# Two fused steps for each layer norm behind the output projection, and the routing logits of a tile inside a later tile's projection

## The chip, the cores and the metric

The kernel runs on one core of a Trainium2 chip. The metric is the device time of one execution in microseconds (us). The core has a matrix engine (TensorE, PE in the rows, with its weight loads as PEld), a vector engine (VectorE, DVE), a scalar engine (ScalarE, ACT), a general engine (GpSimd, POOL) and a queue engine (SyncE, SP) that issues most of the transfers. Each engine works through its own list in order, and semaphores tie the lists together. Matrix results go to PSUM, which has eight banks here used as `ps`; everything else lies in on-chip memory, `mem`.

## What is computed

One layer of a decoder trunk for 512 prompt tokens and 8 sample tokens (520 rows of 1024 values). The part that matters here stands behind the mixing branches:

```python
    mix = merged @ p['w_o']
    x = layer_norm(ALPHA * x + g1 * mix, p['ln1_g'], p['ln1_b'])
    hf = modulate(x, sh2, sc2).reshape(B * T, D_MODEL)
    ...
def layer_norm(x, g, b):
    return (_ln(x) * g.astype(F32) + b.astype(F32)).astype(x.dtype)
def modulate(x, shift, scale):
    return (_ln(x) * (1.0 + scale.astype(F32)) + shift.astype(F32)).astype(x.dtype)
    ...
    grp_logits = (h @ w_grp + b_grp).astype(F32)
    ...
    exp_logits = (h @ w_exp + b_exp).astype(F32).reshape(N, N_GROUPS, EXP_PER_GROUP)
```

The logits (4 groups and 32 experts for each token) choose two experts for each token. The tokens are gathered into blocks, each block goes through its expert, and a last layer norm ends the layer.

## The kernel before, in words

The kernel is written by hand, engine by engine. The stage that the change touches lies at 672 to 769 us of 1358.6.

**Tiles.** The 520 rows are five tiles, worked in the order `ORDER = (4, 0, 1, 2, 3)`: first the tile of 8 sample rows, then four tiles of 128 rows. Below they are called by their place p = 0 to 4 in this order.

**Jobs and places in PSUM.** TensorE's work before the experts is a list of jobs (`plan_jobs`, L88). Job number n writes to the pair of banks n mod 3 (`slot_banks`, L469), so there are three places. `start(job)` makes TensorE wait until the reader of the job three numbers earlier has given that place back (`slot_free0` to `slot_free2`), and `done` counts the job as finished (`job_done`). For each tile there are three jobs: `wo`, the projection by `w_o` (two halves of 512 columns with eight matmuls each in the program, L1848; L1843 for the small tile); `ht`, the transposes of the normed tile (L1824); and `lg`, the logits (L1830). By their numbers all `wo` of p = 1 to 4 share place 2, the `ht` of p = 0 to 3 share place 0, and the `lg` of p = 0 to 3 share place 1 with the `wo` of p = 0. `ht` of p = 4 is in place 2 and `lg` of p = 4 in place 0.

**Who frees a place.** The `wo` place is freed by VectorE's first step on the tile, which reads it (L1363). The `ht` place is freed by ScalarE's copy to `hfT` (L1015). The `lg` place is freed by `add_route_bias` (L1343, its add is L1348) on VectorE, which stands in VectorE's list behind the whole work on a tile: in tile p it is called for tile p - 1.

**VectorE's work on a tile** (L1353 to L1382): multiply the projection by g1 (L1363), add ALPHA times x (L1366), statistics in two halves (L1083, L1084, L1085), add epsilon (L1086) and ask ScalarE for the root (L1010), reciprocal (L1089), subtract the mean and multiply by 1/sigma (L1092), multiply by the gain (L1369), add the bias (L1370); then the same statistics again, L1092, multiply by the scale (L1378) and add the shift (L1379), which writes `hf` in the order that the transposes want, with a stride of 128 elements between values that follow one another. `hf_ready` then lets TensorE transpose and SyncE store the tile to `hf_scratch`.

**What follows the stage.** With all logits there, VectorE and TensorE work out the plan of the expert blocks (L1386 to L1497). GpSimd gathers the rows, and the loop over the blocks starts. Weights of experts 0, 1 and 2 are loaded ahead: expert 0 at 670 us, the first two parts of expert 1 when the last `wo` is done (L612, L613), one part of expert 2 when the last logits are done (L621). Each later load waits for TensorE to finish a block that used its buffers (L636, L637). So no load of a fourth expert is issued before blocks run.

Of the kernel before, what the change touches and what calls it, by code (L numbers as in the profile page):

```python
# [24 lines left out]
ALU = mybir.AluOpType  # L25
# [10 lines left out]
ORDER = (4, 0, 1, 2, 3)  # L36
# [26 lines left out]
LN_EPS = 1e-5  # L63
# [24 lines left out]
def plan_jobs():  # L88

    jobs = [("pack", 0)] + [("xt", i) for i in range(TILES)] + [("modT", 0)]  # L90
    for g in range(2):
        for c in range(4 * g, 4 * g + 4):
            jobs.append(("rx", c))
            if c % 2:
                jobs.append(("mod", LATE_MOD[("rx", c)]))
        for c in range(4 * g, 4 * g + 4):
            jobs += [("ry", c), ("ra", c), ("ri", c)]
            if c % 2:
                jobs.append(("mod", LATE_MOD[("ry", c)]))
    jobs += [("qk", c) for c in range(8)] + [("al", 0)] + [("la", c) for c in range(HEADS)]  # L100
    for g in range(2):
        jobs += [("vs", g), ("v", 2 * g), ("v", 2 * g + 1)]
    jobs += [("kt", i) for i in range(4)]
    for n in range(NCH):
        jobs += [("ds", n), ("gg", n), ("os", n)]
    for c in range(4):
        jobs.append(("ga", c))
        if c:
            jobs.append(("ot", c - 1))
    jobs += [("pa", 0), ("ot", 3), ("pa", 1), ("ot", 4), ("pa", 2), ("pa", 3)]  # L110
    for a, b, g in (("ga", "pa", 1), ("gb", "pb", 0), ("gb", "pb", 1)):
        jobs += [(a, c) for c in range(4 * g, 4 * g + 4)] + [(b, c) for c in range(4 * g, 4 * g + 4)]
    jobs += [("rlT", 0), ("hlT", 0)]
    for p in range(TILES):
        jobs.append(("wo", ORDER[p]))
        if p >= 1:
            jobs += [("ht", ORDER[p - 1]), ("lg", ORDER[p - 1])]
    jobs += [("ht", ORDER[4]), ("lg", ORDER[4]), ("rk", 0), ("table", 0), ("plan", 0)]
    return jobs

# [32 lines left out]
def build(nc, t, outs):  # L154
# [6 lines left out]
    with ExitStack() as ctx:  # L161
# [59 lines left out]
        lnp = area(GE, 2, D)  # L221
# [55 lines left out]
        mv = keep(4)  # L277
# [59 lines left out]
        plan = area(U + 5516, 3 * NBLK + 4).bitcast(I32)  # L337
# [28 lines left out]
        rstd_q = sem("rstd_q")  # L366
        rstd_a = sem("rstd_a")
# [97 lines left out]
        def rows(i):  # L465

            return P if i < 4 else NS
# [602 lines left out]
        def _(v):  # L1070
            steps = [0]

            def link(ins):

                steps[0] += 1
                ins.then_inc(dve_step, 1)
                v.wait_ge(dve_step, steps[0])

            roots = [2]

            def layer_stats(x, r, ask, answer):

                link(v.bn_stats(stats[0:r, 0, :], x[:, 0:512]))  # L1083
                link(v.bn_stats(stats[0:r, 1, :], x[:, 512:1024]))  # L1084
                link(v.bn_aggr(mv[0:r, 0:2], stats[0:r].rearrange("p a b -> p (a b)")))  # L1085
                v.tensor_scalar_add(mv[0:r, 1:2], mv[0:r, 1:2], LN_EPS).then_inc(ask, 1)  # L1086
                roots[0] += 1
                v.wait_ge(answer, roots[0])
                link(v.reciprocal(mv[0:r, 3:4], mv[0:r, 2:3]))  # L1089

            def normalise(out, x, r):
                return v.tensor_scalar(out, x, mv[0:r, 0:1], mv[0:r, 3:4], ALU.subtract, ALU.mult)  # L1092

            def x_stats(i):
# [241 lines left out]
            def modvec(k, i):  # L1337

                if k == 3:
                    return g2b if i < 4 else g2s[0:NS, :]  # L1340
                return bc[:, k, :] if i < 4 else mod_s[0:NS, k, :]

            def add_route_bias(i):  # L1343
                r = rows(i)
                await_job(v, ("lg", i))
                if i == 4:
                    v.wait_ge(iotas, 1)
                link(v.tensor_tensor(LG[0:r, i, :], slot_banks(("lg", i))[0:r, 0, 0:NG + NE], route_b[0:r, :], ALU.add))  # L1348
                v.sem_inc(freed(("lg", i)), 1)
# [3 lines left out]
            for p, i in enumerate(ORDER):  # L1353
                r = rows(i)
                u = lt[0:r, :]
                uh = u.rearrange("p (h n) -> p h n", h=2)
                x = x_tok[0:r, i, :]
                if i == 4:
                    v.wait_ge(mix_ready, 4)
                    link(v.tensor_tensor(u, u, modvec(0, i), ALU.mult))  # L1360
                else:
                    await_job(v, ("wo", i))
                    link(v.tensor_tensor(uh, slot_banks(("wo", i))[0:r], modvec(0, i).rearrange("p (h n) -> p h n", h=2),  # L1363
                                         ALU.mult))
                    v.sem_inc(freed(("wo", i)), 1)
                link(v.scalar_tensor_tensor(u, x, ALPHA, u, ALU.mult, ALU.add))  # L1366
                layer_stats(u, r, rstd_q, rstd_a)
                link(normalise(u, u, r))
                link(v.tensor_tensor(u, u, lnp[0:r, 0, :], ALU.mult))  # L1369
                link(v.tensor_tensor(x, u, lnp[0:r, 1, :], ALU.add))  # L1370
                layer_stats(x, r, rstd_q, rstd_a)
                if p >= 2:
                    v.wait_ge(hf_out[p % 2], 16 * (p // 2))
                    await_job(v, ("ht", ORDER[p - 2]))
                h = hf[p % 2][0:r, :].rearrange("t (k p) -> t p k", k=KD)
                by_k = lambda a: a.rearrange("t (p k) -> t p k", k=KD)
                link(normalise(u, x, r))
                link(v.tensor_tensor(u, u, modvec(2, i), ALU.mult))  # L1378
                link(v.tensor_tensor(h, by_k(u), by_k(modvec(1, i)), ALU.add))  # L1379
                v.sem_inc(hf_ready, 1)  # L1380
                if p >= 1:
                    add_route_bias(ORDER[p - 1])  # L1382
            add_route_bias(ORDER[4])

# [47 lines left out]
            rk = slot_banks(("rk", 0))[:, :, 0:TILES * NE].rearrange("p h (t e) -> p h t e", e=NE)  # L1433
# [131 lines left out]
        def _(pe):  # L1565
# [6 lines left out]
            def done(ins):  # L1572
                ins.then_inc(job_done, 1)
# [29 lines left out]
            out = start(("pack", 0))  # L1603
# [53 lines left out]
            out = start(("modT", 0))  # L1657
# [11 lines left out]
            for g in range(2):  # L1669
                w = weight_tile()  # L1670
                for c in range(4 * g, 4 * g + 4):
                    if c == 0:
                        out = start(("rx", 0))
# [8 lines left out]
                for c in range(4 * g, 4 * g + 4):  # L1682
# [6 lines left out]
                    for job, gate in (("ra", bd[0]), ("ri", bd[1])):  # L1689
                        out = start((job, c))  # L1690
# [13 lines left out]
            for c in range(HEADS):  # L1704
                out = start(("la", c))
# [5 lines left out]
            for g in range(2):  # L1711
                w = weight_tile()
                out = start(("vs", g))
# [5 lines left out]
                for j in range(2 * g, 2 * g + 2):  # L1719
                    out = start(("v", j))  # L1720
# [8 lines left out]
            for i in range(4):  # L1729
                out = start(("kt", i))  # L1730
# [6 lines left out]
            for n in range(NCH):  # L1737
# [8 lines left out]
                out = start(("ds", n))  # L1746
# [13 lines left out]
                for pair_of in range(2):  # L1760
                    for own in (True, False):
                        for odd in range(2):
                            h = 2 * pair_of + odd
# [11 lines left out]
                out = start(("os", n))  # L1775
# [36 lines left out]
            for job, src, m in (("rlT", rl, 11), ("hlT", hl, 9)):  # L1812
                out = start((job, 0))
# [1 line left out]
                    ins = pe.transpose(out[0:m, k // 4, (k % 4) * P:(k % 4 + 1) * P], src[:, k, :], ident[:])  # L1815
                done(ins)

            def route(p):
                i = ORDER[p]
                r = rows(i)  # L1820
                pe.wait_ge(hf_ready, p + 1)
                out = start(("ht", i))
                for k in range(KD):
                    ins = pe.transpose(out[:, k // 4, (k % 4) * P:(k % 4) * P + r], hf[p % 2][0:r, k * P:(k + 1) * P],  # L1824
                                       ident[0:r, 0:r])
                done(ins)
                pe.wait_ge(hfT_ready, p + 1)
                out = start(("lg", i))
                for k in range(KD):
                    ins = pe.matmul(out[0:r, 0, 0:NG + NE], hfT[p % 2][:, k, 0:r], route_w[:, k, :],  # L1830
                                    start=(k == 0), stop=(k == KD - 1))
                done(ins)
# [3 lines left out]
            for p, i in enumerate(ORDER):  # L1836
                r = rows(i)
                out = start(("wo", i))
                if i == 4:

                    for k in range(KD):
                        for g in range(4):
                            ins = pe.matmul(out[32 * g:32 * g + NS, 0, 0:256], Z[:, k, T:NT],  # L1843
                                            wo[g // 2][:, k, (g % 2) * 256:(g % 2 + 1) * 256],
                                            start=(k == 0), stop=(k == KD - 1))
                for h in range(2 if i < 4 else 0):
                    for k in range(KD):
                        ins = pe.matmul(out[0:r, h, :], Z[:, k, i * P:i * P + r], wo[h][:, k, :],  # L1848
                                        start=(k == 0), stop=(k == KD - 1))
                done(ins)  # L1850
                if p >= 1:
                    route(p - 1)
            route(4)

            pe.wait_ge(m_ready, 1)
            out = start(("rk", 0))
# [6 lines left out]
            out = start(("table", 0))  # L1863
            for n in range(2 * TILES):
                r = rows(n // 2)
# [7 lines left out]
            out = start(("plan", 0))  # L1873
# [142 lines left out]
```

## Time and profile before

| | us |
|---|---|
| median of 3 runs | 1359.31 (1359.17 to 1361.44) |
| the profiled execution | 1360.33 |
| its span, first to last instruction | 1358.6 |
| TensorE busy, matmuls | 1080.5 (80%) |
| VectorE busy | 360.0 (26%) |
| ScalarE busy | 235.7 (17%) |
| GpSimd busy | 136.1 (10%) |
| mean granted TensorE clock | 0.897 of 2.4 GHz |

### The profile page before, as it was taken

What the parts mean: (1) busy time and instruction counts of PE and PEld (TensorE: products, weight loads), DVE (VectorE), ACT (ScalarE), POOL (GpSimd) and SP (SyncE); (2) the same over time, 40 slices, a digit from 0 to 9 for tenths busy, and PEclk for the clock granted to TensorE, in tenths of its full rate; (3) what the DMA queues carried; (4) which work ended last, traced back from release to release, by engine and by line L of the source; (5) the groups of instructions that cost most, each with busy time, mean ns of one, the idle gap of its engine ahead of it and who ended that gap; (6) DMA issues with size and microseconds to landing.
All of it is one profiled execution on the core that took longest, in us unless ns stands there. A gap on an engine that the chain in (4) does not pass through costs nothing.

```text
span 1358.6 us, 22923 instructions
## 1 busy us (share of the span) xinstructions
PE 1080.5 (80%) x8654; PEld 738.0 (54%) x8655; DVE 360.0 (26%) x691; ACT 235.7 (17%) x436; POOL 136.1 (10%) x250
## 2 busy tenths in 40 slices
PE   5899989999999999999989337878886555465752
PEld 2787878645666888888744223545553233232420
DVE  3326270061454110010287640000110000000018
ACT  2356380220112300000100100111110000000010
POOL 0100000000000010000000021323332111112200
PEclk9999999899899999999999567989998777777876
DMA  9753531212444211512320835999999999999831
GB/s 368 223 182 130 186 125 63 84 62 96 133 148 160 98 66 62 201 62 82 131 119 31 324 138 218 382 425 412 416 421 422 425 424 424 424 424 424 353 132 63
DMA packets 70237, 307.83 MB, mean 227 GB/s; under 512 B 8974, under 2 KB 17727, under 8 KB 52100
## 3 DMA queue, kind: packets, MB, share of 16 engines
q1 hardware_dynamic: 64778, 296.08, 55.4%
q0 software_dynamic: 5296, 10.70, 2.3%
q8 instruction: 41, 0.67, 0.2%
q10 hardware_dynamic: 108, 0.26, 0.1%
q14 instruction: 14, 0.11, 0.0%
HBM read 295.60 MB, written 15.54 MB: 229 GB/s over the span
## 4 chain that ended last, share of the span: by engine, by line
PE 62%; DMA 19%; DVE 7%; issue 5%; SPq 4%; ACT 2%; DVEq 0%; ACTq 0%; POOLq 0%; POOL 0%
PE ps L1591 32%; DMA mem<-in_we_up 17%; PE ps L1891 10%; PE ps L1900 4%; PE ps L1724 4%; PE ps L1848 3%; SPq L502 2%; PE ps L1748 1%; PE ps L1883 1%; SPq L516 1%; PE ps L1950 1%; DMA mem<-in_w_mod 1%; PE ps L1830 1%; PE ps L1769 1%; PE ps L1766 1%
## 5 line engine op out<-in xcount | busy, mean ns | idle before, releaser
L1591 PE MATMUL ps<-mem 128*128 128x260 f32 (+1 forms) x2080 | 469.6, 386 | 8.0 <-ACTq L901 3.8
L1591 PEld LDWEIGHTS ps<-mem 128*128 128x128 f32 (+1 forms) x2080 | 391.6, 190 | 81.7 <-issue 15.2
L1891 PE MATMUL ps<-mem 128*32 128x256 f32 x3008 | 213.2, 446 | 150.4 <-DMA mem<-in_we_up 115.4
L1891 PEld LDWEIGHTS ps<-mem 128*32 128x32 f32 x3008 | 124.2, 128 | 223.1 <-issue 193.6
L1513 DVE TENSOR_TENSOR mem<-mem,ps 64x256 f32<-64x256 f32 x47 | 19.9, 423 | 391.1 <-ACT mem L1042 391.1
L1900 PE MATMUL ps<-mem 128*32 128x256 f32 x1504 | 92.6, 387 | 6.6 <-issue 6.2
L774 POOL DMA_INDIRECT pair_scratch<-mem x47 | 47.8, 1017 | 344.9 <-DVE mem L1506 335.8
L1042 ACT ACTIVATE mem<-ps 64x256 f32<-64x256 f32 x47 | 17.6, 375 | 349.6 <-PE ps L1891 349.6
L1900 PEld LDWEIGHTS ps<-mem 128*32 128x32 f32 x1504 | 44.9, 111 | 39.8 <-issue 16.4
L1848 PE MATMUL ps<-mem 128*128 128x512 f32 x128 | 59.3, 624 | 0.0
L1724 PE MATMUL ps<-mem 128*128 128x512 f32 x128 | 56.4, 601 | 0.0
L747 POOL DMA_INDIRECT mem<-hf_scratch,mem x49 | 51.4, 1050 | 41.8 <-POOL mem L784 39.9
L970 ACT ACTIVATE mem<-ps,mem 128x520 f32<-128x520 f32 x16 | 11.1, 694 | 179.8 <-PE ps L1591 179.8
L1848 PEld LDWEIGHTS ps<-mem 128*128 128x128 f32 x128 | 25.2, 200 | 31.3 <-issue 31.3
L1724 PEld LDWEIGHTS ps<-mem 128*128 128x128 f32 x128 | 24.5, 193 | 30.9 <-issue 30.9
L1506 DVE COPY mem<-ps 128x256 f32<-128x256 f32 x47 | 20.0, 425 | 76.5 <-PE ps L1900 76.5
L1329 DVE TENSOR_TENSOR mem<-mem,ps 128x520 f32<-128x520 f32 x8 | 5.6, 697 | 102.9 <-PE ps L1591 102.9
L1048 ACT ACTIVATE mem<-ps 128x128 f32<-128x128 f32 x47 | 13.0, 277 | 94.1 <-PE ps L1950 94.1
L1950 PEld LDWEIGHTS ps<-mem 64*128 64x128 f32 x94 | 14.7, 204 | 26.7 <-issue 26.7
L739 POOL MEMSET mem<- 128x256 f32 x2 | 0.6, 312 | 269.6 <-DVEq L1380 269.5
L1988 PE MATMUL ps<-mem 128*128 128x512 f32 (+1 forms) x40 | 19.4, 644 | 10.0 <-DMA mem<-pair_scratch 10.0
L1950 PE MATMUL ps<-mem 64*128 64x64 f32 x94 | 20.7, 300 | 6.9 <-issue 5.4
(302 smaller groups left out, 831.8 us busy)
## 6 DMA issues: line engine op xcount, KB each, us to landing
mem<-in_we_gate SPq DMA_DIRECT2D x32, 2048.0 KB, 26.8
mem<-in_we_up SPq DMA_DIRECT2D x32, 2048.0 KB, 31.6
mem<-in_we_down SPq DMA_DIRECT2D x32, 2048.0 KB, 27.0
mem<-in_w_in SPq DMA_DIRECT2D x14, 2048.0 KB, 9.0
mem<-in_w_mod SPq DMA_DIRECT2D x8, 2048.0 KB, 8.2
mem<-in_w_mod SPq DMA_DIRECT2D x8, 1024.0 KB, 19.4
out<-mem SPq DMA_DIRECT2D x13, 512.0 KB, 5.3
mem<-in_state_gla SPq DMA_DIRECT2D x8, 512.0 KB, 4.0
```

What stands on the lines that cost most here:

```text
L502: sp.dma_start(ring[s], t[name][0][:, col:col + 512].rearrange("(k p) n -> p k n", p=P))\
L747: pool.indirect_dma_start(xg[j], None, hf_dram.rearrange("t (q d) -> (t q) d", q=QT), bass.IndirectOffsetOnAxis(ap=gidx[j][:, 0:1], axis=0 ...
L774: pool.indirect_dma_start(pair_dram.rearrange("t (q d) -> (t q) d", q=QT), bass.IndirectOffsetOnAxis(ap=sidx[j][:, 0:1], axis=0), yb[j], N ...
L1506: v.tensor_copy(yb[j], ps[:, 4 + j, 0:QD]).then_inc(y_ready[j], 1)
L1513: v.tensor_tensor(act[j][0:64, :], sg[j][64:128, :], ps[64:128, 2 + j, 0:QD], ALU.mult)\
L1591: ins = pe.matmul(out[0:m, h, 0:HALF], w[:, k, col:col + m], src[:, k, h * HALF:(h + 1) * HALF], start=(k == 0), stop=(k == KD - 1))
L1724: ins = pe.matmul(out[:, i, :], hT[:, k, at:at + P], w[:, k, :], start=(k == 0), stop=(k == KD - 1))
L1848: ins = pe.matmul(out[0:r, h, :], Z[:, k, i * P:i * P + r], wo[h][:, k, :], start=(k == 0), stop=(k == KD - 1))
L1891: ins = pe.matmul(ps[CAP * q:CAP * q + CAP, 2 + j, 0:QD], xT[j][:, k, :], w[:, k, (q % 2) * QD:(q % 2 + 1) * QD], start=(k == 0), stop=(k ...
L1900: ins = pe.matmul(ps[CAP * q:CAP * q + CAP, 4 + j, 0:QD], acT[j][:, k % 2, k // 2, :], wd[:, k // 2, k % 2, q * QD:(q + 1) * QD], start=(k ...
L1950: ins = pe.transpose(ps[:, 6 + j, c * 64:(c + 1) * 64], act[j][0:64, :].rearrange("s (p c) -> s c p", c=2)[:, c, :], ident[0:64, 0:64])
L1988: ins = pe.matmul(ps[0:r, 2 * (p % 4) + h, :], share[p][k][0:r, 0:r], yp[i][0:r, k, 512 * h:512 * h + 512], start=(k == 0), stop=(k == 1))
```

## The change

Three things are changed together.

1. **Norms in two fused steps.** `layer_stats` and `normalise` are split into `layer_variance` (statistics, epsilon, ask for the root) and `layer_rstd` (wait for the root, reciprocal). Between them stands a new step that needs only the mean: (u - mean) * gain. Behind the reciprocal stands the second: * 1/sigma + bias. It is the same for the second norm with scale and shift. The add of epsilon is now waited for on VectorE itself, and the question to ScalarE is a step of its own.
2. **Logits inside a later projection.** TensorE no longer runs `lg` of tile p - 1 right behind its `ht`. It runs `lg` of tile p - 2 between the first and the second half of `wo` of tile p.
3. **The bias add one tile later.** In tile p VectorE calls `add_route_bias` for tile p - 2 and no longer for p - 1; the last three stand behind tile p = 4. The order of the job numbers, and with it every job's place in PSUM, is the same as before.

```diff
     for p in range(TILES):
+        if p >= 2:
+            jobs.append(("lg", ORDER[p - 2]))
         jobs.append(("wo", ORDER[p]))
         if p >= 1:
-            jobs += [("ht", ORDER[p - 1]), ("lg", ORDER[p - 1])]
...
-                v.tensor_scalar_add(mv[0:r, 1:2], mv[0:r, 1:2], LN_EPS).then_inc(ask, 1)
+                link(v.tensor_scalar_add(mv[0:r, 1:2], mv[0:r, 1:2], LN_EPS))
+                v.sem_inc(ask, 1)
+
+            def layer_rstd(r, answer):
+
                 roots[0] += 1
                 v.wait_ge(answer, roots[0])
                 link(v.reciprocal(mv[0:r, 3:4], mv[0:r, 2:3]))
...
-                layer_stats(u, r, rstd_q, rstd_a)
-                link(normalise(u, u, r))
-                link(v.tensor_tensor(u, u, lnp[0:r, 0, :], ALU.mult))
-                link(v.tensor_tensor(x, u, lnp[0:r, 1, :], ALU.add))
-                layer_stats(x, r, rstd_q, rstd_a)
+                layer_variance(u, r, rstd_q)
+                link(v.scalar_tensor_tensor(u, u, mv[0:r, 0:1], lnp[0:r, 0, :], ALU.subtract, ALU.mult))
+                layer_rstd(r, rstd_a)
+                link(v.scalar_tensor_tensor(x, u, mv[0:r, 3:4], lnp[0:r, 1, :], ALU.mult, ALU.add))
+                layer_variance(x, r, rstd_q)
+                link(v.scalar_tensor_tensor(u, x, mv[0:r, 0:1], modvec(2, i), ALU.subtract, ALU.mult))
+                layer_rstd(r, rstd_a)
...
-                link(normalise(u, x, r))
-                link(v.tensor_tensor(u, u, modvec(2, i), ALU.mult))
-                link(v.tensor_tensor(h, by_k(u), by_k(modvec(1, i)), ALU.add))
+                link(v.scalar_tensor_tensor(h, by_k(u), mv[0:r, 3:4], by_k(modvec(1, i)), ALU.mult, ALU.add))
                 v.sem_inc(hf_ready, 1)
-                if p >= 1:
-                    add_route_bias(ORDER[p - 1])
+                if p >= 2:
+                    add_route_bias(ORDER[p - 2])
+            add_route_bias(ORDER[3])
             add_route_bias(ORDER[4])
...
+                    if h == 0 and p >= 2:
+                        logits(p - 2)
                 done(ins)
                 if p >= 1:
-                    route(p - 1)
-            route(4)
+                    turn_hf(p - 1)
+            logits(3)
+            turn_hf(4)
+            logits(4)
```

TensorE, from the projection of tile p = 2 to that of p = 4, in the kernel before (`L1848` is `wo`, `L1824` is `ht`, `L1830` is `lg`; a count behind x is of further instructions):

```order
L1848 MATMUL ps<-mem 128x512 [waits slot_free2]
L1848 MATMUL ps<-mem 128x512 x15
L1824 MATMUL ps<-mem 128x128 [waits slot_free0,hf_ready]
L1824 MATMUL ps<-mem 128x128 x7
L1830 MATMUL ps<-mem 128x36 [waits slot_free1,hfT_ready]
L1830 MATMUL ps<-mem 128x36 x7
L1848 MATMUL ps<-mem 128x512 [waits slot_free2]
L1848 MATMUL ps<-mem 128x512 x15
```

The same place in the changed kernel, from `ht` of p = 1 to `ht` of p = 2 (`L1856` is `wo`, `L1828` is `ht`, `L1838` is `lg`):

```order
L1828 MATMUL ps<-mem 128x128 [waits slot_free0,hf_ready]
L1828 MATMUL ps<-mem 128x128 x7
L1856 MATMUL ps<-mem 128x512 [waits slot_free2]
L1856 MATMUL ps<-mem 128x512 x7
L1838 MATMUL ps<-mem 128x36 [waits slot_free1,hfT_ready]
L1838 MATMUL ps<-mem 128x36 x7
L1856 MATMUL ps<-mem 128x512 x8
L1828 MATMUL ps<-mem 128x128 [waits slot_free0,hf_ready]
L1828 MATMUL ps<-mem 128x128 x7
```

The logits of p = 1, which stood behind the transposes of the same tile, now stand between two halves of the projection of p = 3, and their wait for `slot_free1` with them; eight matmuls of that projection are behind it.

VectorE, the second norm of tile p = 2 to the first step of p = 3, before:

```order
L1086 TENSOR_SCALAR mem<-mem 128x1 [waits dve_step]
L1089 RECIPROCAL mem<-mem 128x1 [waits rstd_a]
L1092 TENSOR_SCALAR mem<-mem 128x1024 [waits job_done,hf_out0,dve_step]
L1378 TENSOR_TENSOR mem<-mem 128x1024 [waits dve_step]
L1379 TENSOR_TENSOR mem<-mem 128x128x8 [waits dve_step]
L1348 TENSOR_TENSOR mem<-ps,mem 128x36 [waits dve_step,job_done]
L1363 TENSOR_TENSOR mem<-ps,mem 128x1024 [waits dve_step,job_done]
```

and in the changed kernel (`L1351` is the add of `add_route_bias`, `L1366` the first step of the next tile):

```order
L1088 TENSOR_SCALAR mem<-mem 128x1 [waits dve_step]
L1375 SCALAR_TENSOR_TENSOR mem<-mem 128x1024 [waits dve_step]
L1095 RECIPROCAL mem<-mem 128x1 [waits rstd_a,dve_step]
L1382 SCALAR_TENSOR_TENSOR mem<-mem 128x128x8 [waits job_done,hf_out0,dve_step]
L1351 TENSOR_TENSOR mem<-ps,mem 8x36 [waits dve_step,iotas,job_done]
L1366 TENSOR_TENSOR mem<-ps,mem 128x1024 [waits dve_step,job_done]
```

Three steps of the norm became two, with the wait for ScalarE's root behind the first. The bias add at the end of tile p = 2 is now that of the small tile p = 0 (8x36) and no longer that of p = 1 (128x36).

## Rows read from the trace of the kernel before

**Rows 1.** Page, part 4: shares of the chain that ended last, by line.

```profile
PE ps L1591 32%; DMA mem<-in_we_up 17%; PE ps L1891 10%; PE ps L1900 4%; PE ps L1724 4%; PE ps L1848 3%; SPq L502 2%; PE ps L1748 1%; PE ps L1883 1%; SPq L516 1%; PE ps L1950 1%; DMA mem<-in_w_mod 1%; PE ps L1830 1%; PE ps L1769 1%; PE ps L1766 1%
```

**Rows 2.** Timeline of TensorE: start, duration, line, form, count, idle before and its releaser.

```profile
675.84 14.00 PE L1848 MATMUL ps<-mem 128*128 128x512 f32 x32
692.22 0.66 PE L1824 MATMUL ps<-mem 8*128 8x8 f32 x8 [2.38 <-DVEq L1380]
693.31 0.69 PE L1830 MATMUL ps<-mem 128*8 128x36 f32 x16 [0.43 <-ACTq L1017]
693.93 15.66 PE L1848 MATMUL ps<-mem 128*128 128x512 f32 x32
709.42 1.04 PE L1824 MATMUL ps<-mem 128*128 128x128 f32 x8
711.69 1.98 PE L1830 MATMUL ps<-mem 128*128 128x36 f32 x16 [1.23 <-ACTq L1017]
713.50 15.68 PE L1848 MATMUL ps<-mem 128*128 128x512 f32 x32
...
761.87 1.97 PE L1824 MATMUL ps<-mem 128*128 128x128 f32 x8 [10.72 <-DVEq L1380]
765.07 3.63 PE L1830 MATMUL ps<-mem 128*128 128x36 f32 x16 [1.23 <-ACTq L1017]
```

**Rows 3.** Timeline of VectorE, same columns, in that stage.

```profile
690.22 1.89 DVE L1379 TENSOR_TENSOR mem<-mem 8x1024 f32<-8x1024 f32 x1
...
709.62 1.22 DVE L1363 TENSOR_TENSOR mem<-ps,mem 128x1024 f32<-128x1024 f32 x1 [2.25 <-PE ps L1848]
...
714.38 0.16 DVE L1089 RECIPROCAL mem<-mem 128x1 f32<-128x1 f32 x1 [0.27 <-ACT mem L1010]
...
724.47 0.20 DVE L1348 TENSOR_TENSOR mem<-ps,mem 128x36 f32<-128x36 f32 x1 [0.15 <-DVE mem L1379]
...
747.10 1.23 DVE L1363 TENSOR_TENSOR mem<-ps,mem 128x1024 f32<-128x1024 f32 x1 [2.85 <-PE ps L1848]
...
768.74 0.20 DVE L1348 TENSOR_TENSOR mem<-ps,mem 128x36 f32<-128x36 f32 x1 [6.63 <-PE ps L1830]
```

**Rows 4.** Groups by form, 675 to 765: count, busy us and mean ns, idle before.

```profile
L1379 DVE TENSOR_TENSOR mem<-mem 128x1024 f32<-128x1024 f32 x4 | 7.7, 1933 | 0.1
L1092 DVE TENSOR_SCALAR mem<-mem 128x1024 f32<-128x1024 f32 x8 | 6.5, 814 | 0.3
...
L1369 DVE TENSOR_TENSOR mem<-mem 128x1024 f32<-128x1024 f32 x4 | 4.9, 1226 | 0.1
```

**Rows 5.** Groups by form at the kernel's end, from 1314: the last norm's fused steps.

```profile
L1557 DVE SCALAR_TENSOR_TENSOR mem<-mem 128x1024 f32<-128x1024 f32 x4 | 5.1, 1284 | 0.1
L1554 DVE SCALAR_TENSOR_TENSOR mem<-mem 128x1024 f32<-128x1024 f32 x4 | 5.1, 1276 | 0.0
```

**Rows 6.** Stretches: length, busy PE, PEld, DVE, ACT, POOL, granted clock, DMA share, GB/s.

```profile
693.90:709.50 15.60, 15.60 (x36) 6.86 (x34) 12.23 (x18) 0.41 (x2) 0.00 (x0) 0.89 0.09 35
733.10:747.00 13.90, 13.90 (x35) 6.20 (x35) 10.05 (x16) 0.41 (x2) 0.00 (x0) 1.00 0.10 39
751.20:761.80 10.60, 0.00 (x0) 0.00 (x0) 9.64 (x14) 0.41 (x2) 0.00 (x0) 0.53 0.69 295
761.80:769.00 7.20, 5.60 (x24) 5.06 (x24) 0.39 (x2) 2.31 (x2) 0.62 (x2) 0.50 0.89 311
781.00:797.00 16.00, 5.38 (x86) 4.05 (x86) 12.80 (x40) 0.00 (x0) 0.19 (x1) 0.50 0.00 1
```

**Rows 7.** Chain that ended last, 860 to 1310, in order of time: start, duration, what.

```profile
868.11 24.86 DMA mem<-in_we_up
893.11 6.39 PE ps L1891 x64
...
903.33 3.66 PE ps L1891 x64
...
1192.96 4.96 PE ps L1891 x64
```

More of the change, by code:

```diff
@@ L114, in plan_jobs @@
     for p in range(TILES):
+        if p >= 2:
+            jobs.append(("lg", ORDER[p - 2]))
         jobs.append(("wo", ORDER[p]))
         if p >= 1:
-            jobs += [("ht", ORDER[p - 1]), ("lg", ORDER[p - 1])]
-    jobs += [("ht", ORDER[4]), ("lg", ORDER[4]), ("rk", 0), ("table", 0), ("plan", 0)]
+            jobs.append(("ht", ORDER[p - 1]))
+    jobs += [("lg", ORDER[3]), ("ht", ORDER[4]), ("lg", ORDER[4]), ("rk", 0), ("table", 0), ("plan", 0)]
     return jobs
@@ L1079, in _, with layer_variance @@
             roots = [2]
-            def layer_stats(x, r, ask, answer):
+            def layer_variance(x, r, ask):
                 link(v.bn_stats(stats[0:r, 0, :], x[:, 0:512]))
@@ L1089, in layer_stats @@
                 link(v.reciprocal(mv[0:r, 3:4], mv[0:r, 2:3]))
-            def normalise(out, x, r):
-                return v.tensor_scalar(out, x, mv[0:r, 0:1], mv[0:r, 3:4], ALU.subtract, ALU.mult)
             def x_stats(i):
@@ L1816, in _, with turn_hf @@
                 done(ins)
-            def route(p):
+            def turn_hf(p):
                 i = ORDER[p]
@@ L1826, in route, with logits @@
                 done(ins)
+            def logits(p):
+                i = ORDER[p]
+                r = rows(i)
                 pe.wait_ge(hfT_ready, p + 1)
```

## The prediction

> **What bounds the kernel now.** I read the chain that ended last first [rows 1]. It runs on TensorE up to the experts and later on the loads of expert weights; the stage of the change (lines 1848 and 1830) is a few per cent of it. The stage was then read in order of time, TensorE beside VectorE. The reader is to see how they alternate. TensorE ends the projection of p = 1 at 675.84 + 14.00 = 689.84 and must wait 2.38 us for VectorE to finish the small tile [rows 2, 3]. From then on TensorE is the bound: each time VectorE starts a tile it had waited for the projection (2.25 us at 709.62, 2.85 at 747.10) [rows 3]. Behind the last projection VectorE is the bound again: TensorE waits 10.72 us for the last tile, then transposes, ScalarE's copy (1.23 us), logits and the last bias add at 768.74 end the stage [rows 2, 3]. What I compare is therefore the start of that add.
>
> Does a shift of it reach the end? Everything behind it hangs on the block plan. The DMA share is 0.00 between 781 and 797 [rows 6]: the weights loaded ahead have landed some 15 us before blocks run, and the next loads wait for blocks. The later waits for weights (24.86 us at 868.11) [rows 7] are waits for loads that TensorE's blocks release. So I pass a shift on one to one.
>
> **Fused norms.** Per norm one step of 0.814 and two of 1.226 (the strided one 1.933) go [rows 4]; two fused ones come. The last norm of the kernel already has this form, with a per-row scalar: 1.276 and 1.284 us [rows 5]. No row shows the strided fused step; its bounds are 1.284, if the stride cost nothing in this form, and 1.284 + 2 x 0.71 = 2.70, if the stride's extra (1.933 - 1.226 = 0.71) came twice. I take 1.933 + 0.06 = 1.99, since the fused form costs 0.06 over the plain one. First norm: 0.814 + 1.226 + 1.226 - 1.276 - 1.284 = 0.71 less. Second: 0.814 + 1.226 + 1.933 - 1.276 - 1.99 = 0.71 less. The reciprocal now waits 0.27 us for the root [rows 3]; the root will hide under a step of 1.28, but the separate question costs the gap of 0.15 that other separate increments show [rows 3]: 0.12 less, and one gap of 0.04 goes. That is 0.87 a norm, 1.74 a tile. A tile's work, 709.62 to 724.32 (the add at 724.47 less its gap) = 14.70 us, becomes 12.96.
>
> The Trainium skill, page "VectorE: DVE Perf Modes", section "Rules for kernel authors", says not to fuse chained VectorE steps for speed, because the flush behind each step comes anyway. Followed to the letter, a tile would stay at 14.70. [rows 5] speak otherwise, since 1.276 us replace 0.814 + 1.226.
>
> **The first tile.** `hf` of p = 0 is ready at 692.11 - 1.74 = 690.4. TensorE turns it (0.66), and VectorE reads the projection of p = 1 (1.22), which frees place 2 at about 691.9. The projection of p = 2, which began at 693.93, begins at 692.0. Its halves take 7.0 us each at full clock (14.00 for both), the small logits 0.69 between them [rows 2]: it ends at 706.7, where it ended at 709.6. Here the gain is 2.9 us, of which 1.66 is a clock that fell to 0.89 in the mean before [rows 6] (15.66 against 14.00) and that I expect up, as TensorE now idles 1.5 us in two pieces in place of 2.38 and 0.43. With the fall it ends at 708.4.
>
> **The moved logits and their place.** This decides. `lg` of p = 1 stands in the middle of the projection of p = 3 and needs place 1. The place is held by `lg` of p = 0 until its bias is added, and that add now stands behind VectorE's whole work on p = 2. Let D be the time at which the projection of p = 2 is done. VectorE frees place 1 at D + 12.96 + 0.15 + 0.18 and TensorE sees it 0.1 later: D + 13.4. TensorE begins the projection of p = 3 when place 2 is free (D + 1.4) and has its first half at D + 8.4. It then stands still for 5.0 us, with the second half queued behind the logits. The cover that these logits had (the add of p - 1 at the end of the tile before) is gone. With logits (1.98) and second half (7.0) the next projection is done at D + 22.4. Before, a period was 709.62 to about 729.2 = 19.6.
>
> Would TensorE pass the waiting logits and do the second half meanwhile? At 710.84 place 2 was free, and the logits waited for ScalarE until 711.69, yet the projection began only behind them, at 713.50 [rows 2, 3]. It doesn't pass. The Trainium skill, page "TensorE: Matmul & The Clock Gate", section "Architectural detail", has TensorE's queue pull weight loads ahead but not matmuls; by that rule, too, the stall stands, and the trace agrees with the 1.8 us from 711.69 to 713.50.
>
> **The clock.** In the 10.6 us without TensorE work the clock is at 0.53, and it stays at 0.50 (1.2 GHz) through the transposes and logits that follow [rows 6]. Logits then take 3.63 us and not 1.98, transposes 1.97 and not 1.04 [rows 2]. After a wait for weights the first expert matmuls take 6.39 or 4.96 us (the most and the least of seven such pieces) and not 3.66 [rows 7]: resumed matmuls lose 1.30 to 2.73, 2.0 in the middle. A stall of 5.0 us is longer than the 2.38 that had the clock fall at 693.9, so I expect a fall in each: 1.65 on the logits, 2.0 on the second half. A period is 22.4 + 3.7 = 26.1. There are two such periods (p = 2 to 3, with the add of p = 0, and p = 3 to 4, with that of p = 1): 706.7, 732.8, 758.9. The last projection, done at 747.1 before, is 11.8 us late.
>
> **The end of the stage.** VectorE finishes p = 4 at + 12.96. Now the third victim: `lg` of p = 3 also waits for place 1 (the add of p = 2, behind p = 4), where it was long done before, and `ht` of p = 4 is queued behind it. From the end of the last projection: 13.4, logits of p = 3 at low clock 3.63, transposes 1.97, copy and hand-over 1.23, logits of p = 4 3.63: 23.9. Before it was 768.74 - 747.10 = 21.6. The shorter tile gives 1.74, the logits in front cost 4. The stage ends at 782.8 in place of 768.74: 14.1 us late.
>
> Other queues: SyncE's loads of expert 1 start with the last projection, 11.8 us later, and take some 11 us; they end before the plan does, under the idle transfers of [rows 6], which also cover the load behind the last logits. ScalarE's copies and roots keep their order and wait for nothing new. These cost nothing.
>
> **Sum.** The profiled execution (1360.33, span 1358.6) is 1.0 above the median 1359.31. Median + 14.1 = 1373.4; I say 1373.
>
> **The rivals.**
> The clock stays up in the two stalls. For it: between the projections of p = 3 and p = 4 there were waits and small matmuls for 4 us, and the clock stayed at 1.00 [rows 6]. Against: a stall of 5.0 with logits behind it makes 7 us without projection work. Then 706.7 + 2 x 22.4 + 23.9 = 775.4, 6.7 late: 1366.
> Faster, because no place is waited for. It needs the bias add before the first half is done, a tile of VectorE under about 8 us, or a place that I read wrongly. Periods of 1.4 + 7.0 + 1.98 + 7.0 = 17.4 put the last projection at 741.5, hf at 754.5 and the last add 6.9 behind (as before): 761.4, 7.3 early: 1352. The names of the places speak against it (`slot_free1` in front of the logits).
> The experts' stage absorbs the shift, since its transfers are the bound later: about 1360. Against: the loads start from the blocks, and the transfers idle before them [rows 6].
> Fusing gains nothing, as the rule above would have it: each tile of 14.70 adds 1.74 four times (first tile, two stalls, last tile): 1380.
> The change certainly does the fusing and the move, as the instruction order shows; that rival is out.
>
> **How the numbers follow.** Forecast 0.69, clock stays up 0.20, faster 0.05, absorbed 0.05, fusing worthless 0.01. Inside the forecast the bounds are a fall at p = 2 as well (+ 1.7) and 2.73 in place of 2.0 twice (+ 1.5): 1376.6; and 1.30 twice (- 1.4): 1372. The strided step's bounds, four times on the path, are - 2.8 and + 2.8: 1370.6 and 1376.2. A fall in one stall only lies at 1370. The range takes in the clock's rival below and the larger of these above, with a part of the other: 1365.5 to 1377.5. About 0.2% (2.7 us) is what a measurement of this kernel can tell from no change. Faster by more than that 0.05, within it 0.05, slower 0.90.
>
> **What would show it.** Right: between the halves of the projections of p = 3 and p = 4 TensorE idles about 5 us, released by VectorE's bias add; logits there take near 3.6 us; a tile on VectorE takes 13.0; the logits of p = 3 start behind VectorE's last tile. The chain of waits then runs over VectorE's whole tile in every period, where it ran over TensorE. Wrong: if these logits start right behind the first half, the place argument falls; if the granted clock is 1.00 over both stalls, the 7.4 us for the clock falls; if the last add is late by 14 and the end by less, the passing on falls.

## The result

| | us |
|---|---|
| before, median of 4 runs beside the change | 1359.28 (1359.17 to 1361.44) |
| changed kernel, median of 4 runs | 1372.2 (1371.0 to 1373.15) |
| ratio, with 95% interval | 1.0096 (1.0078 to 1.0114) |
| span of the profiled execution, before and after | 1358.6 and 1371.4 |

The change makes the kernel slower by 12.9 us, about 1%. The forecast was 1373 with a range of 1365.5 to 1377.5.

Line numbers have moved: `wo` of 128 rows is L1856 now, `ht` L1828, `lg` L1838; on VectorE a tile starts with L1366 and ends with L1382, and the bias add is L1351 with its release of the place at L1352.

The timeline of TensorE in the changed kernel, in the columns of [rows 2]:

```profile
677.51 14.00 PE L1856 MATMUL ps<-mem 128*128 128x512 f32 x32
692.24 0.66 PE L1828 MATMUL ps<-mem 8*128 8x8 f32 x8 [0.73 <-DVEq L1383]
693.62 7.13 PE L1856 MATMUL ps<-mem 128*128 128x512 f32 x16 [0.72 <-DVEq L1368]
700.68 0.69 PE L1838 MATMUL ps<-mem 128*8 128x36 f32 x16
701.30 7.13 PE L1856 MATMUL ps<-mem 128*128 128x512 f32 x16
708.27 1.04 PE L1828 MATMUL ps<-mem 128*128 128x128 f32 x8
709.81 7.13 PE L1856 MATMUL ps<-mem 128*128 128x512 f32 x16 [0.50 <-DVEq L1368]
722.06 3.60 PE L1838 MATMUL ps<-mem 128*128 128x36 f32 x16 [5.12 <-DVEq L1352]
725.47 9.40 PE L1856 MATMUL ps<-mem 128*128 128x512 f32 x16
...
748.44 3.60 PE L1838 MATMUL ps<-mem 128*128 128x36 f32 x16 [5.06 <-DVEq L1352]
751.84 9.87 PE L1856 MATMUL ps<-mem 128*128 128x512 f32 x16
761.55 1.04 PE L1828 MATMUL ps<-mem 128*128 128x128 f32 x8
775.27 3.60 PE L1838 MATMUL ps<-mem 128*128 128x36 f32 x16 [12.69 <-DVEq L1352]
778.68 1.95 PE L1828 MATMUL ps<-mem 128*128 128x128 f32 x8
781.86 3.63 PE L1838 MATMUL ps<-mem 128*128 128x36 f32 x16 [1.23 <-ACTq L1019]
```

The reader is to see three waits for one and the same releaser, L1352: 5.12 us between the halves of the projection of p = 3, 5.06 between those of p = 4, and 12.69 in front of the logits of p = 3 at the end. In [rows 2] logits never waited for VectorE. VectorE's timeline shows the add that they wait for:

```profile
708.47 1.23 DVE L1366 TENSOR_TENSOR mem<-ps,mem 128x1024 f32<-128x1024 f32 x1 [3.18 <-PE ps L1856]
...
719.48 1.97 DVE L1382 SCALAR_TENSOR_TENSOR mem<-mem 128x1024 f32<-128x1024 f32 x1
721.67 0.18 DVE L1351 TENSOR_TENSOR mem<-ps,mem 8x36 f32<-8x36 f32 x1 [0.23 <-DVE mem L1382]
734.91 1.23 DVE L1366 TENSOR_TENSOR mem<-ps,mem 128x1024 f32<-128x1024 f32 x1 [13.05 <-PE ps L1856]
```

The tile of p = 2 takes 708.47 to 721.45, 13.0 us where it took 14.7. Then comes the add of p = 0, and TensorE goes on at 722.06. VectorE itself then idles 13.05 us for the next projection. A period is 734.91 - 708.47 = 26.4 us. The two engines no longer overlap as [rows 3] showed; they take turns. The waits of 675 to 790 us, by whom (total, times, longest):

```profile
DVE mem L1366 <- PE ps L1856: 29.7, 3, 13.5
...
PE ps L1838 <- DVEq L1352: 22.9, 3, 12.7
```

The stretches of the changed kernel, in the columns of [rows 6], have the clock:

```profile
708.45:716.90 8.45, 7.95 (x24) 3.58 (x22) 7.84 (x11) 1.23 (x2) 0.00 (x0) 1.00 0.00 0
716.90:722.06 5.16, 0.04 (x2) 0.03 (x1) 4.44 (x7) 0.20 (x1) 0.00 (x0) 0.79 0.00 0
722.06:734.90 12.84, 12.84 (x34) 7.58 (x35) 0.00 (x0) 0.00 (x0) 0.00 (x0) 0.69 0.10 41
748.44:761.75 13.31, 13.31 (x34) 7.77 (x35) 0.00 (x1) 0.00 (x0) 0.00 (x0) 0.66 0.10 41
```

It falls in the stall and is low in the mean over the logits and second half behind it. The chain that ended last runs over VectorE's whole tile in each period and then over TensorE's logits and second half; from p = 2 to p = 3 (start, duration, what):

```profile
701.37 7.08 PE ps L1856 x16
708.47 1.24 DVE mem L1366
...
719.48 1.98 DVE mem L1382
722.06 3.60 PE ps L1838 x16
725.66 9.23 PE ps L1856 x16
734.91 1.24 DVE mem L1366
```

By the pages, VectorE has 9% of that chain over the whole span, where it had 7% before.

### The profile page after: what moved, and what is told of

It reads as the page before. It is cut to its first block, busy times and chain, and to the rows that moved or that the text cites. A ratio compares the mean times of both kernels' runs of the same rounds, so it can differ in the third digit from the quotient of the medians.

```text
span 1371.4 us, 22933 instructions
## 1 busy us (share of the span) xinstructions
PE 1091.1 (80%) x8654; PEld 745.7 (54%) x8655; DVE 353.0 (26%) x681; ACT 235.7 (17%) x436; POOL 136.1 (10%) x250
## 4 chain that ended last, share of the span: by engine, by line
PE 61%; DMA 19%; DVE 9%; issue 5%; SPq 4%; ACT 2%; DVEq 0%; ACTq 0%; POOLq 0%; POOL 0%
PE ps L1595 31%; DMA mem<-in_we_up 17%; PE ps L1903 10%; PE ps L1912 4%; PE ps L1728 4%; PE ps L1856 2%; SPq L504 1%; PE ps L1752 1%; PE ps L1838 1%; PE ps L1895 1%; SPq L518 1%; PE ps L1962 1%; DMA mem<-in_w_mod 1%; PE ps L1773 1%; PE ps L1770 1%
## 5 line engine op out<-in xcount | busy, mean ns | idle before, releaser
L1595 PEld LDWEIGHTS ps<-mem 128*128 128x128 f32 (+1 forms) x2080 | 392.8, 190 | 82.2 <-issue 15.1
L1856 PE MATMUL ps<-mem 128*128 128x512 f32 x128 | 61.8, 641 | 1.7 <-DVEq L1368 1.7
L1856 PEld LDWEIGHTS ps<-mem 128*128 128x128 f32 x128 | 25.8, 207 | 33.1 <-issue 30.8
L1838 PE MATMUL ps<-mem 128*128 128x36 f32 (+1 forms) x80 | 15.1, 366 | 24.1 <-DVEq L1352 22.9
L1962 PEld LDWEIGHTS ps<-mem 64*128 64x128 f32 x94 | 14.7, 204 | 26.7 <-issue 26.7
L1838 PEld LDWEIGHTS ps<-mem 128*128 128x128 f32 (+1 forms) x80 | 14.5, 283 | 27.1 <-issue 25.4
```

The source lines that it names most:

```text
L1595: ins = pe.matmul(out[0:m, h, 0:HALF], w[:, k, col:col + m], src[:, k, h * HALF:(h + 1) * HALF], start=(k == 0), stop=(k == KD - 1))
L1962: ins = pe.transpose(ps[:, 6 + j, c * 64:(c + 1) * 64], act[j][0:64, :].rearrange("s (p c) -> s c p", c=2)[:, c, :], ident[0:64, 0:64])
```

## The experiments

Twelve runs followed, in three groups, each group beside the kernel before on its own chip; so ratios are compared first. Stage and rest are read from one trace of each run. The stage is measured from the start of the projection of p = 1 to the end of the last logits. "Rest" is from the first expert matmul to the end of the span.

| kernel | ratio (95% interval) | stage, us | rest, us |
|---|---|---|---|
| before | 1 | 92.9 | 554.8 |
| the change | 1.0096 (1.0078 to 1.0114) | 108.0 | 551.1 |
| the change again | 1.0121 (1.0086 to 1.0156) | 108.1 | 554.2 |
| norms only | 0.9966 (0.9949 to 0.9984) | 87.9 | 553.5 |
| move only | 1.0143 (1.0119 to 1.0166) | 116.3 | 551.7 |
| early add | 0.9939 (0.9916 to 0.9963) | 87.3 | 553.7 |
| early add again | 0.9948 (0.9927 to 0.9969) | 85.6 | 552.0 |
| two places | 0.9955 (0.9932 to 0.9978) | 85.2 | 552.5 |
| add in the middle | 1.0000 (0.9991 to 1.0010) | 94.1 | 550.5 |
| 11 added matmuls | 1.0114 (1.0092 to 1.0136) | 107.9 | 551.5 |
| 5 added matmuls | 1.0086 (1.0059 to 1.0113) | 101.5 | 557.1 |
| late plan | 1.0080 (1.0056 to 1.0104) | 92.7 | 554.9 |
| clock kept, too much | 1.0071 (1.0046 to 1.0096) | 92.4 | 549.1 |
| clock kept, sized | 0.9900 (0.9869 to 0.9931) | 84.2 | 549.9 |

### Each half of the change alone

The norms alone are the changed kernel with the old order of TensorE and the old place of the add:

```diff
-                if p >= 2:
-                    add_route_bias(ORDER[p - 2])
-            add_route_bias(ORDER[3])
+                if p >= 1:
+                    add_route_bias(ORDER[p - 1])
...
-                    if h == 0 and p >= 2:
-                        logits(p - 2)
...
                     turn_hf(p - 1)
-            logits(3)
+                    logits(p - 1)
```

> The fused norms alone; TensorE's order and the bias add stand as in the kernel before. Place theory (the loss comes from the logits waiting for place 1): no stall can arise, since the add of p - 1 stays in tile p. VectorE's first and last tile are 1.74 us shorter each and the middle ones are hidden under TensorE, so the stage ends 3.5 us early: about 1355.8, 3.5 under the kernel before. Rival (the fused steps themselves cost, through the separate question to ScalarE or the extra gaps): at or above 1359.

Measured: 1351.85 against 1357.61, a ratio of 0.9966, which is 4.6 us. The interval (2 to 7 us) holds the expected 3.5. The stage is 5.0 us shorter; one period lost the lower clock that the trace before has in two, which is 1.7 of it.

The move alone is the kernel before with only the moved logits and the later add (the same edits the other way round, on the old norms).

> The old norms with the logits moved and the bias add a tile late. Place theory: tiles of 14.70 on VectorE in place of 12.96 make each stall 1.74 longer (6.8 us in place of 5.1), and the first and last tile give nothing, so four times 1.74 = 7.0 us more than the changed kernel's 1372.2: about 1379. Rival (the loss is the interruption of the projection, whatever VectorE does): no dependence on the tile's length in the middle, so only the first and the last tile count: 1372.2 + 3.5 = 1375.7.

Measured: 1378.35, ratio 1.0143, which is 0.0047 or 6.4 us above the change's own. Against the second measurement of the change (1.0121) it would be only 3.0 us, so the ratios alone do not part 7.0 from the rival's 3.5. The traces do:

```profile
725.15 3.60 PE L1837 MATMUL ps<-mem 128*128 128x36 f32 x16 [6.80 <-DVEq L1351]
...
753.75 3.60 PE L1837 MATMUL ps<-mem 128*128 128x36 f32 x16 [6.75 <-DVEq L1351]
```

The stalls of 5.12 and 5.06 us have become 6.80 and 6.75, longer by the 1.7 us that the old norms are longer. The stage is 8.3 us longer than the change's. Of these, 1.6 are a lower clock in the first half of the projection of p = 2 (8.76 us and not 7.13), and 6.7 stand against the 7.0 expected. So the stall ends with VectorE's tile, and the fused norms made the move less bad, not worse.

### The place is freed earlier, or isn't shared

```diff
                     v.sem_inc(freed(("wo", i)), 1)
+                if p >= 2:
+                    add_route_bias(ORDER[p - 2])
                 link(v.scalar_tensor_tensor(u, x, ALPHA, u, ALU.mult, ALU.add))
...
-                if p >= 2:
-                    add_route_bias(ORDER[p - 2])
             add_route_bias(ORDER[3])
```

> The changed kernel with the bias add of p - 2 moved from the end of tile p to behind VectorE's first step on it, so that place 1 is free 1.7 us into the tile; the logits still stand between the halves. Place theory: no stall, no fall of the clock, a period of 17.4 to 17.6 us and the last projection done near 742, logits of p = 3 done under VectorE's last tile: the stage ends 6 to 7 us before that of the kernel before, 1352 to 1354. Rival (the interruption of the projection costs): stays near 1370.

Measured: 1350.96, ratio 0.9939. The second time (to stand beside the last kernel) it was 0.9948:

> The early-add kernel once more, to stand beside the next one on the same chip. Every theory: a ratio to before of 0.994, 0.992 to 0.996.

The halves of the projection now close up around the logits:

```profile
709.37 7.13 PE L1856 MATMUL ps<-mem 128*128 128x512 f32 x16 [0.50 <-DVEq L1368]
716.35 1.87 PE L1838 MATMUL ps<-mem 128*128 128x36 f32 x16
718.05 7.11 PE L1856 MATMUL ps<-mem 128*128 128x512 f32 x16
```

A period is 17.2 us (725.20 - 708.04 between VectorE's first steps), and the logits take 1.87 us between halves, less than the 1.98 they took on their own. Interrupting a projection costs nothing beyond the logits.

The next kernel leaves the add as late as the change has it and gives the logits of p = 0 to 3 two spare banks by turns:

```diff
+        def lg_out(i):
+            p = ORDER.index(i)
+            return ps[:, 6 + p % 2:7 + p % 2, :] if p < 4 else slot_banks(("lg", i))
...
-                out = start(("lg", i))
+                if p in (1, 2, 3):
+                    pe.wait_ge(slot_free[1], INDEX[("lg", i)] // 3 - 1)
+                else:
+                    start(("lg", i))
+                out = lg_out(i)
```

> The changed kernel with the bias add left where the change put it, at the end of tile p, but the logits of p = 0 to 3 written by turns to two spare banks, so that they wait for the add of two tiles back. Place theory: like the early add, 1352 to 1354, though the add is as late as in the change. Rival (the lateness of the add itself, or its position on VectorE, costs): stays near 1372.

Measured: 1350.87, ratio 0.9955. With the add as late as ever, the loss is gone. Its lateness is harmless by itself; it costs only through the shared place. These two kernels, with L1352 as the releaser of all three waits, settle the cause.

Even so the move gains little over the fused norms alone, whose interval (0.9949 to 0.9984) overlaps with both. The traces of norms only and of the first early add both have one fall of the clock, in the projection of p = 2, and their stages are 87.9 and 87.3 us: 0.6 us for the move.

### The add in the middle of the tile

The add of p - 2 stands behind `layer_variance(x, r, rstd_q)`, the second statistics of tile p.

> The changed kernel with the bias add of p - 2 behind the second statistics of tile p, some 9.7 us after the projection of the tile; the first half is done 8.4 us after it. Place theory: graded with the add's time, a stall of 1.4 us in each of two periods in place of 5.1, the logits of p = 3 free of VectorE's last tile; 3 us more than with the early add if the clock holds, up to 6 if it falls in both: a ratio to the kernel before of 0.996 to 0.999. Rival (a late add costs a fixed amount wherever it stands in the tile): stays near 1.009.

Measured: ratio 1.0000 (0.9991 to 1.0010), above the expected 0.996 to 0.999. The stalls are 1.48 and 1.43 us, as worked out, so the cost is graded with the add's time. But the stage is 94.1 us, 6.8 longer than with the early add. Stalls explain 2.9. Most of the rest, 3.4, is the clock, which fell in both periods,

```profile
719.90:728.70 8.80, 8.80 (x20) 3.82 (x20) 1.70 (x1) 0.00 (x0) 0.00 (x0) 0.81 0.15 60
740.40:749.10 8.70, 8.70 (x19) 3.72 (x19) 1.72 (x1) 0.00 (x0) 0.00 (x0) 0.80 0.15 60
```

1.7 us for each second half (8.81 and not 7.11). I had also been wrong on the logits of p = 3: they still wait for the add in tile p = 4 (9.06 us) and run right before the last transposes. That costs nothing here: from the transposes of p = 3 to the end of the stage it is 20.5 us with either place of the add.

### What the clock costs

Added matmuls on a spare bank, read by nobody, fill the stall of the changed kernel:

```diff
+                    if h == 0 and p >= 3:
+                        for n in range(11):
+                            pe.matmul(ps[0:r, 6, :], Z[:, n % KD, i * P:i * P + r], wo[0][:, n % KD, :],
+                                      start=True, stop=True)
                     if h == 0 and p >= 2:
                         logits(p - 2)
```

> The changed kernel with 11 added matmuls of 128x512 (4.8 us at full clock) on a spare bank, whose results nobody reads, between the first half and the logits of the projections of p = 3 and p = 4, so that TensorE works through most of the stall. Clock theory (3.7 us of each period beyond the stall is lost to the lower clock): the granted clock stays at 1.00 in both periods, logits take 1.9 us and not 3.6, the second half 7.1 and not 9.4 to 9.9; two periods give back some 7.5 us: about 7.5 under the changed kernel, a ratio to before near 1.004, though more work is done. Rival (the logits and the second half are slow for another reason, as a bank or weights that wait): no gain, ratio 1.009 or above.

Measured: ratio 1.0114, no gain. The size was wrong: one such matmul is two instructions of 0.437 us, so the eleven took 9.6 us and ran 4.5 past the stall, which ate what the clock gave back. The logits did fall to 1.87 and the second halves to 7.11. With five in place of eleven:

> As the kernel with 11 added matmuls, but 5: one such matmul of the program is two instructions of 0.437 us in the trace (22 rows took 9.6 us), so 5 take 4.4 us and fit into the stall of 5.1, where 11 ran 4.5 us past it. Results of the added matmuls are read by nobody. Clock theory: clock 1.00 over both periods, periods of 22.3 us in place of 26.4 and 26.8; stage 8 us shorter than the changed kernel's, ratio to before about 0.006 lower than the change's (1.0035). Rival (the slow logits and second half are not the clock's): periods stay above 26, ratio as the change's.

and beside it, on the same chip, the changed kernel again:

> The changed kernel once more, to stand beside the next one on the same chip. Every theory: a ratio to before of 1.0096 within its interval, 1.008 to 1.011.

The five, in the timeline of TensorE and in two stretches of a period each:

```profile
716.93 4.45 PE L1860 MATMUL ps<-mem 128*128 128x512 f32 x10
722.24 1.95 PE L1838 MATMUL ps<-mem 128*128 128x36 f32 x16 [0.85 <-DVEq L1352]
724.01 7.11 PE L1856 MATMUL ps<-mem 128*128 128x512 f32 x16
```

```profile
708.40:731.00 22.60, 21.25 (x68) 10.57 (x67) 12.30 (x17) 1.43 (x3) 0.00 (x0) 1.00 0.06 23
731.00:755.20 24.20, 22.90 (x68) 11.14 (x67) 12.31 (x17) 1.43 (x3) 0.00 (x0) 0.93 0.06 22
```

In the changed kernel, run again beside it, those periods were 26.6 and 26.9 us at a mean clock of 0.81. The first came down to 22.6, which is the 22.4 of the prediction without a fall; in the second the clock fell behind an idle gap of 0.80 and the logits, and 1.7 came back. So 4.0 us of a period of 26.6 are the clock's, by the first period. The stage is 6.6 us shorter. The total is 0.0035 or 4.8 us lower in the ratio, and the two intervals overlap; the gain is shown in the stage and not settled at the end, where this trace also has the longest rest of all (557.1).

### Does a shift reach the end

Ten steps of 1.23 us on dead data, on VectorE ahead of the plan of the kernel before, delay nothing but the plan:

```diff
             add_route_bias(ORDER[4])
+            for n in range(10):
+                link(v.tensor_tensor(lt, lt, x_tok[:, 0, :], ALU.min))
```

> The kernel before with ten added VectorE steps of 128x1024 (1.23 us and a gap of 0.03 each, 12.6 us) on dead data ahead of the plan, behind the last logits; nothing else moves. Passing-on theory: the end comes 12.6 us later, a ratio near 1.0093. Rival (the experts' stage, bound by its transfers later, takes in a third of a delay, as the profiled pair of before and after suggests with 16.5 us at the first block and 12.8 at the end): 8 to 9 us, ratio 1.006.

Measured: 1370.96 against 1358.25, 12.7 us in the medians; the ratio's interval is 7.6 to 14.1 us, which doesn't exclude the rival. The trace supports whole passing on: rest is 554.9 us against 554.8. In the table, rest goes from 549.1 to 557.1 us without following where the blocks began (793 to 827 us), and the changed kernel alone has 551.1 and 554.2. The 3.7 us that the trace after has less than the one before lie in this spread. They arise in the first blocks: what took 59.2 us in the trace before (803.75 to 862.96) took 55.4 in the one after (820.29 to 875.70). One part of it is the clock, as in forty matmuls of 4.49 us that took 2.82 after; another is idle time before matmuls for which the profile shows no releaser.

### A version that beats both

The early add leaves TensorE idle for VectorE three times and for the gather once, and the clock low from there into the blocks. Matmuls on a spare bank, as above, were put in these waits: first 20, 18, 20 and 8.

> The early-add kernel with added matmuls of 128x512 on a spare bank, whose results nobody reads, where TensorE waits for VectorE or the gather: 20 before the transposes of p = 4, 18 behind the last logits, 20 ahead of the table, 8 ahead of the first block. Clock theory: transposes and logits of p = 4 take 1.04 and 1.98 us and not 1.97 and 3.63, the plan's matmuls half, the first block 3.7 and not 5 to 6: 2.6 + 1.4 + 2.0 + 1.5 = 6 to 8 us under the early-add kernel, a ratio to before near 0.989. Rival (these matmuls count little for the clock, or the added ones delay the path): at or above the early-add kernel, 0.994.

Measured: ratio 1.0071. They carry the same mistake of size: the first 20 took 19.1 us where 9.4 were to be filled. The clock was up (the table's matmuls 2.52 us and not 4.01), but the path was delayed. With 10, 10, 10 and 5:

> The early-add kernel with added matmuls sized to fit the waits: 10 (8.7 us) before the transposes of p = 4, 10 behind the last logits, 10 ahead of the table, 5 (4.4 us) ahead of the first block; nobody reads their results. Clock theory: transposes and logits of p = 4, the plan's matmuls and the first block run at full clock (1.04, 1.98, 1.7, 2.5 and 3.7 us in place of 1.97, 3.63, 2.9, 4.0 and 6.0), some 7.5 us under the early-add kernel, ratio 0.9885. Rival (the experts' stage takes the gain in, since its transfers bound it later): at the early-add kernel's ratio.

Measured: 1345.35 against 1358.86, ratio 0.9900 (0.9869 to 0.9931). From the logits of p = 3 into the first block the granted clock is 0.91 where the first early add had 0.54:

```profile
745.20:796.00 50.80, 44.87 (x228) 23.09 (x231) 31.28 (x96) 4.81 (x8) 6.74 (x12) 0.91 0.58 226
```

```profile
746.40:797.00 50.60, 13.34 (x121) 10.95 (x120) 31.09 (x96) 4.81 (x8) 5.64 (x11) 0.54 0.52 209
```

The first of these is the version with added matmuls, the second the first run of the early add; in the second run, beside this one, the clock was 0.50 from 745.20 to 796.00. The medians of the same chip are 5.8 us apart, a little under the 7.5 expected. From the projection of p = 1 to the first block it takes 116.8 us against 120.6. These 3.8 us are shown; the rest, 549.9 against 552.0, lies in its spread. The 3.8 are fewer than expected: the clock dipped inside the added matmuls twice (20 instructions took 10.53 and 10.13 us, 8.7 at full clock), the last logits took 2.38 and not 1.98, and the first block ran at 5.35 and not 3.7. It is the fastest kernel of this study, 13.5 us under the kernel before.

## Why the prediction was right, point by point

- **The bound.** Right. TensorE bound the stage before. After, the two take turns, and the chain runs over VectorE's whole tile in each period: 13.6 us from its start to the logits, then 12.8 of TensorE.
- **Fused norms.** Expected 12.96 us a tile, measured 13.0. The three contiguous fused steps of a tile took 1.28 each and the strided one 1.96 to 2.00, where 1.99 was taken. Norms alone gained, so the rule against fusing on the page "VectorE: DVE Perf Modes" of the Trainium skill doesn't hold here; the measured steps decide. The same line of that page asks to keep the number of steps small, which is what fusing does; the prediction read only its first half.
- **The first tile.** The trace after begins the stage 1.67 us later than the one before (677.51 against 675.84), by work ahead that didn't change. Less this, the projection of p = 2 begins at 691.95 and ends at 706.8; 692.0 and 706.7 were forecast. That the clock stayed up here was in part luck: of ten traces with this same piece of code, two (the first early add and the add in the middle) have it fall, and the first half takes 8.83 us and not 7.13.
- **The place.** Stalls of 5.12 and 5.06 us, 5.0 forecast, released by the bias add. The two edits that free the place and the one that lengthens the tile show that it is the cause. TensorE did not pass the waiting logits, as said: the second half waited behind them, though with the place free it starts without any wait.
- **The clock.** Fell in both stalls, as forecast, and stayed low through logits of 3.60. The term for the second half was mis-sized: 2.0 us taken, 9.40 - 7.1 = 2.3 and 9.87 - 7.1 = 2.8 measured, the second above the 2.73 that was the bound. Periods were 26.4 and 26.8, not 26.1.
- **The end of the stage.** 785.5 - 761.75 = 23.8 us, 23.9 forecast; the logits of p = 3 stood in front of the last tile's transposes, the third victim.
- **The sum.** The stage grew by 108.0 - 92.9 = 15.1 us and not 14.1, from the clock term. In this trace 1.7 more stood ahead of it, 0.3 less between it and the first block, and 3.7 less in the rest, so the spans differ by 12.8. The medians differ by 12.9. The forecast of 14.1 was 1 us short in the stage and met the end within 1.2; that is in part luck, since the prediction had taken what lies in front and behind as nothing. The change again, with a rest of 554.2, had medians 16.8 us apart (1375.68 against 1358.86), inside the range but 2.7 over the forecast.
- **Ahead of the stage.** The 1.7 may not be chance. The change, its repeat and the two versions of it with matmuls added in the stalls begin the stage at 677.07 to 677.64; the kernel before, the late plan and the move only begin it at 675.63 to 675.84. No run shows why.

## What to carry to other kernels

When work is moved to where there is time for it, follow its buffer too: who gives the place back, and what stands ahead of that release on its engine. A release that stood behind a whole tile was harmless while the next user came later, and became a barrier on an in-order engine once the user came earlier; moving the release to the tile's front turned a loss of 1% into a gain of 0.5 to 0.6%, of which the fused norms alone give 0.3%. Price a stall of TensorE with the clock that it costs, and count a matmul's instructions in the trace before you fill a gap with it.

## What the runs showed of the hardware that I had not expected

- The clock fell after stalls of only 1.48 and 1.43 us with logits of 1.95 behind them, in both periods of the kernel with the add in the middle; I had allowed for it but not expected it twice. With 5 added matmuls it fell after an idle gap of 0.80 us and the logits, but not after one of 0.85 and the same logits.
- Matmuls whose results nobody reads can pay. Where TensorE would have waited, they made the transposes of p = 4 take 1.04 us in place of 1.97 and its logits 2.38 in place of 3.63.
- Code that is the same in all kernels, ahead of the stage, ended between 672.96 and 677.64 us in the traces, and the experts' stage took 549.1 to 557.1: two spreads as large as many a change's effect. A kernel run twice kept the first within 0.44 us (677.51 and 677.07, 675.37 and 675.60), but not the second (551.1 and 554.2).
